# Scan sums spread from turned rows by ones on two row halves, and experts' outputs added by token

### What does this kernel compute?

```python
def ssd_chunked(x, dt, a_head, bm, cm):          # two chunks of 128 tokens, 32 heads in 4 groups
    ...
    a_cs = jnp.cumsum(a, axis=-1)
    seg = a_cs[..., :, None] - a_cs[..., None, :]
    causal = jnp.tril(jnp.ones((L, L), dtype=bool))
    decay = jnp.where(causal, jnp.exp(jnp.where(causal, seg, 0.0)), 0.0)
    ...
    return (y_diag + y_off).reshape(b, t, h, p)

def hierarchical_moe(h, ...):                    # 32 experts of width 512, top 2 per token
    ...
    hid = jax.nn.silu(lax.ragged_dot(xs, w_gate, sizes)) * lax.ragged_dot(xs, w_up, sizes)
    out = lax.ragged_dot(hid.astype(xs.dtype), w_down, sizes)
    out = out * weights[order][:, None].astype(out.dtype)
    y = jnp.zeros_like(t).at[tok].add(out.astype(t.dtype))
    return y.reshape(B, S, D)

def second_block(...):
    ...
        x = x + g2[:, None, :] * y_ffn
    return rmsnorm(x, final_g)
```

### What was edited?

In the scan, TensorE turns the running sums of all heads once (each chunk's sums twice over, so that they fill 128 rows), GpSimd multiplies these rows by a pick matrix that keeps one head's row in each block of 128 columns, and two matmuls of ones, one over rows 0 to 63 and one over rows 64 to 127, spread them. For the experts, g2 is spread along the free axis and multiplied into each pair's outputs, which VectorE now reads in both halves; the residual is turned by token before the experts, and the spread has the selection as weights and adds into it by token. The further passes are nested in one branch, and the count is read before the first pass.

```diff
+            with eng.If(n_max > b * CAP):
+                do_pass(b)
+                if b + 1 < NPASS:
+                    further_passes(eng, n_max, do_pass, b + 1)
...
-                        nc.gpsimd.tensor_copy(abc[:, n % 2, :].rearrange("p (h t) -> p h t", h=4),
-                                              dta[:, h0:h0 + 4].unsqueeze(2).to_broadcast([P, 4, P])
+                    nc.gpsimd.tensor_tensor(v3(seg_rows[:, rnd % 2, :], P),
+                                            acs_rows.unsqueeze(1).to_broadcast([P, 4, P]),
+                                            con("seg_pick")[:, 4 * rnd:4 * rnd + 4].unsqueeze(2).to_broadcast([P, 4, P]),
+                                            ALU.mult).then_inc(sem_("seg_rows"), 1)
...
+            tr(bank[6][:, P:2 * P], acs_twice[:], ident).then_inc(sem_("acs_turned"), 1)
...
-                for j in range(4):
-                    last = mm(bank[4 + n % 2][:, j * P:(j + 1) * P], abc[:, n % 2, j * P:(j + 1) * P], upper,
-                              start=True, stop=True)
+                for c in range(TT):
+                    rows_c = slice(c * 64, (c + 1) * 64)
+                    mm(bank[4 + c][:], ones[rows_c, :], seg_rows[rows_c, rnd % 2, :], start=True, stop=True
+                       ).then_inc(sem_("seg_done"), 1)
...
+            for half in range(2):
+                mm(bank[4 + half][:, 0:512], ones, g2_diag[:, half * 512:(half + 1) * 512], start=True,
+                   stop=True).then_inc(sem_("g2_done"), 1)
...
+            for c in range(TT):
+                pe.wait_ge(sem_("part_ready"), c + 1)
+                for half in range(2):
+                    for k in range(4):
+                        last = tr(bank[2 * c + half][:, k * P:(k + 1) * P], resid[:, 4 * half + k, c * P:(c + 1) * P],
+                                  ident)
+                    last.then_inc(sem_("rtok_done"), 1)
...
+            pe.wait_ge(sem_("rtok_read"), 4)
...
-                    for m in range(2):
-                        j = 2 * q + m
-                        last = mm(b[:, m, :], oute[:, r, j * P:(j + 1) * P], selT[:, r, :],
-                                  start=True, stop=True)
-                    last.then_inc(sem_("spread_done"), 1)
+                    mm(bank[6 + q % 2][:], selT[:, r, c * P:(c + 1) * P], oute[:, r, half * 512:(half + 1) * 512],
+                       start=True, stop=True).then_inc(sem_("spread_done"), 1)
...
-            moe_pass(0)
             pe.wait_ge(sem_("counted"), 1)
             n_max = pe.value_load(cnt_i[0:1, 0:1], min_val=0, max_val=T)
-            for b in range(1, NPASS):
-                with pe.If(n_max > b * CAP):
-                    moe_pass(b)
-
-            for half in range(2):
-                pe.wait_ge(sem_("x_final"), 4 * half + 4)
-                for c in range(TT):
-                    for k in range(4):
-                        last = tr(bank[2 * c + half][:, k * P:(k + 1) * P], resid[:, half * 4 + k, c * P:(c + 1) * P], ident)
-                    last.then_inc(sem_("xT_done"), 1)
+            moe_pass(0)
+            further_passes(pe, n_max, moe_pass)
...
-            def read_first_half(r, v):
-                act.wait_ge(sem_("down_used"), v + 1)
-                f(oute[:, r, 0:512], bank[4][:], ACT.Copy).then_inc(sem_("oute_ready"), 1)
...
+            f(rsum[:, 2:3], ones[:, 0:1], ACT.Sqrt)
+            act.wait_ge(sem_("x_final"), 1)
+            f(oute[:, 0, :], r_tok[:, 0, :], ACT.Square, accum_out=ssum[:, 0:1]).then_inc(sem_("out_sq"), 1)
...
-            def read_second_half(r, v):
-                dve.wait_ge(sem_("down_used"), v + 1)
-                V.tensor_copy(oute[:, r, 512:D], bank[5][:]).then_inc(sem_("oute_ready"), 1)
+            def read_out(r, v):
+                for half, done in enumerate(("down_half", "down_used")):
+                    dve.wait_ge(sem_(done), v + 1)
+                    tt(oute[:, r, half * 512:(half + 1) * 512], bank[4 + half][:], g2_row[:, half * 512:(half + 1) * 512],
+                       ALU.mult).then_inc(sem_("oute_ready"), 1)
...
-            for k in range(KD):
-                stt(resid[:, k, :], yacc[:, k, :], mod[:, 40 + k:41 + k], resid[:, k, :], ALU.mult,
-                    ALU.add).then_inc(sem_("x_final"), 1)
...
+            stt(oute[:, 1, :], r_tok[:, 1, :], 1.0, r_tok[:, 1, :], ALU.mult, ALU.mult,
+                accum_out=ssum[:, 1:2]).then_inc(sem_("out_sq"), 1)
```

More of the change, by code:

```diff
@@ L71 @@
 CONSTS = [("ident", P), ("upper", P), ("before", P), ("ones", P), ("swap", P), ("ssm_mask", P), ("att_mask", 2 * T),
-          ("cos", T), ("sin", T), ("slot", CAP), ("place", EP)]
+          ("cos", T), ("sin", T), ("slot", CAP), ("place", EP), ("seg_pick", 32)]
 def offsets(table):
@@ L184, in program @@
         xds = v3(carve(region, 2 * 8 * HD), 8 * HD)
-        abc = v3(sc1_t[:, 0:1024], 512)
+        seg_rows = v3(sc1_t[:, 0:1024], 512)
         ein = v3(sc1_t[:, 1024:2048], 512)
@@ L218, in program @@
         xe = v3(sc2_t[:], KD * 2 * CAP)
-        yacc = scr1
+        r_tok = v3(sc1_t[:], D)
+        g2_diag = sc1_t[:, 0:D]
+        g2_row = resid_t[:, 0:D]
         wsel = v3(stat[:], 2 * TT * CAP)
@@ L236, in program @@
         gs1, gs2, g1h = sb("gs1", 8), sb("gs2", 8), sb("g1h", 8)
-        acs = sb("acs", 64)
+        acs, acs_twice = sb("acs", 64), sb("acs_twice", 128)
         lamp = sb("lamp", 128)
@@ L251, in program @@
         dt_rows = rt[:, 14 * TT:14 * TT + T]
+        acs_rows = rt[:, 512:640]
         logit_rows = stat[:, 2 * T:3 * T]
@@ L351, in program, with further_passes @@
         NPASS = T // CAP
+        def further_passes(eng, n_max, do_pass, b=1):
+            with eng.If(n_max > b * CAP):
+                do_pass(b)
+                if b + 1 < NPASS:
+                    further_passes(eng, n_max, do_pass, b + 1)
+                    eng.sem_inc(sem_("passes_done"), 1)
         block = ctx.enter_context(nc.Block())
@@ L489, in rest, with more @@
                 refill(0, NPAIR - 1, v + NPAIR - 1, gates=False)
-            rest(0)
             sp.wait_ge(sem_("counted"), 1)
             n_max = sp.value_load(cnt_i[0:1, 0:1], min_val=0, max_val=T)
-            for b in range(1, NPASS):
[L495 to L499, removed]
+            rest(0)
+            def more(b):
+                sp.wait_ge(sem_("gate_used"), b * NPAIR)
+                load_gates(0, 0)
+                refill(1, 0, b * NPAIR)
+                rest(b * NPAIR)
+            further_passes(sp, n_max, more)
             for c in range(TT):
@@ L511, in _ @@
             nc.gpsimd.memset(glu_v[:, :, 0:CK - 1], 0.0).then_inc(sem_("padded"), 1)
-            n = 0
             pool.wait_ge(sem_("decay_ready"), 1)
+            pool.wait_ge(sem_("acs_rows"), 1)
             for g in range(G):
@@ L623, in norm @@
                         last = mm(bank[7][:, 0:T], ones, part, start=i == 0, stop=i == 2)
-                    last.then_inc(sem_(p + "_sum"), 1)
+                    last.then_inc(sem_("norm_sum"), 1)
                 for k in range(KD):
@@ L668, in _ @@
             mm(bank[6][:, 2 * H:3 * H], ones, dta[:, 0:H], start=True, stop=True).then_inc(sem_("acs_done"), 1)
-            for u in range(2):
-                unit_halves("glu", u, hT)
+            unit_halves("glu", 0, hT)
+            pe.wait_ge(sem_("decay_diff"), 1)
+            tr(bank[6][:, P:2 * P], acs_twice[:], ident).then_inc(sem_("acs_turned"), 1)
+            unit_halves("glu", 1, hT)
             pe.wait_ge(sem_("xbc_ready"), 12)
@@ L681, in _, with seg @@
                 last.then_inc(tile_done, 1)
[L683 to L687, removed]
-                for j in range(4):
-                    last = mm(bank[4 + n % 2][:, j * P:(j + 1) * P], abc[:, n % 2, j * P:(j + 1) * P], upper,
-                              start=True, stop=True)
-                last.then_inc(sem_("seg_done"), 1)
+            def seg(rnd):
+                pe.wait_ge(sem_("seg_rows"), rnd + 1)
+                if rnd:
+                    pe.wait_ge(sem_("seg_masked"), 2 * rnd)
+                for c in range(TT):
+                    rows_c = slice(c * 64, (c + 1) * 64)
+                    mm(bank[4 + c][:], ones[rows_c, :], seg_rows[rows_c, rnd % 2, :], start=True, stop=True
+                       ).then_inc(sem_("seg_done"), 1)
             order = [(g, hf, c) for g in range(G) for hf in range(2) for c in range(TT)]
@@ L711, in _ @@
                        stop=True).then_inc(sem_("state_done"), 1)
-                seg(2 * rnd)
-                seg(2 * rnd + 1)
+                seg(rnd)
                 (unit_halves if name == "glu" else unit_512)(name, u, hT)
@@ L751, in _ @@
             pe.wait_ge(sem_("cn_part"), 1)
-            mm(bank[7][:, 0:T], ones, scr2[:, 0, :], start=True, stop=True).then_inc(sem_("cn_sum"), 1)
+            mm(bank[7][:, 0:T], ones, scr2[:, 0, :], start=True, stop=True).then_inc(sem_("norm_sum"), 1)
             def cn_squares():
@@ L879, in _ @@
```

(104 more changed lines are left out.)

13 lines of the change are left out of this document (4 added, 9 removed).

### What did one profiled run look like?

The page is one execution under the profiler, slowest core; times in us unless marked ns, Lnnn a source line. Parts: engine busy times, 40 slices in busy tenths (PEclk is TensorE's granted clock), DMA queues, the critical chain, the costliest instruction groups (busy, mean ns, idle before and its releaser), DMA issues.

```text
span 1451.3 us, 18299 instructions
## 1 busy us (share of the span) xinstructions
PE 1360.8 (94%) x6948; PEld 974.3 (67%) x6948; DVE 610.1 (42%) x1271; ACT 237.4 (16%) x437; POOL 56.7 (4%) x59
## 2 busy tenths in 40 slices
PE   6999999999989999996998999769999999999994
PEld 4888888888878888885865778644444443444442
DVE  2662388998335777504024444342122121321212
ACT  1321133211112000002102340221111111101111
POOL 0001001200001111000000000010000000000000
PEclk9999999999999999999999999979999999999997
DMA  5445333335366887858333333449999999999960
GB/s 194 174 132 158 116 116 117 117 116 174 125 207 243 298 300 257 250 159 348 112 121 116 113 120 117 182 171 429 427 429 428 429 428 429 428 428 429 428 270 33
DMA packets 118109, 350.76 MB, mean 242 GB/s; under 512 B 5152, under 2 KB 66592, under 8 KB 105760
## 3 DMA queue, kind: packets, MB, share of 16 engines
q1 hardware_dynamic: 115824, 348.69, 62.7%
q10 hardware_dynamic: 2224, 1.23, 0.3%
HBM read 348.86 MB, written 1.05 MB: 241 GB/s over the span
## 4 chain that ended last, share of the span: by engine, by line
PE 86%; DMA 7%; DVE 5%; issue 1%; ACT 1%; SPq 0%; DVEq 0%; ACTq 0%
PE bank L591 43%; PE bank L935 18%; DMA arena<-in_w_up 6%; PE bank L780 5%; PE bank L980 4%; PE bank L860 4%; PE bank L917 2%; PE bank L802 2%; PE bank L630 1%; PE bank L689 1%; PE bank L726 1%; PE bank L818 1%; DVE stat L1325 0%; DVE scratch L1813 0%; DMA arena<-in_x 0%
## 5 line engine op out<-in xcount | busy, mean ns | idle before, releaser
L591 PE MATMUL bank<-hT,dense 128*128 128x256 f32 x2112 | 463.5, 382 | 7.9 <-ACT hT L1041 7.9
L591 PEld LDWEIGHTS bank<-hT,dense 128*128 128x128 f32 x2112 | 403.4, 192 | 64.4 <-issue 9.2
L935 PE MATMUL bank<-arena,scratch 128*64 128x512 f32 x768 | 168.2, 594 | 5.5 <-DMA arena<-in_w_up 4.1
L591 PE MATMUL bank<-arena,dense 128*128 128x256 f32 x768 | 167.8, 381 | 0.0
L591 PEld LDWEIGHTS bank<-arena,dense 128*128 128x128 f32 x768 | 146.9, 191 | 20.6 <-issue 0.3
L935 PEld LDWEIGHTS bank<-arena,scratch 128*64 128x64 f32 x768 | 57.1, 137 | 111.5 <-issue 111.5
L935 PE MATMUL bank<-arena,hT 128*64 128x512 f32 x512 | 113.4, 595 | 0.0
L1820 DVE TENSOR_TENSOR hT<-hT,bank 128x512 f32<-128x512 f32 x16 | 16.6, 1039 | 219.6 <-PE bank L935 219.6
L1417 DVE SCALAR_TENSOR_TENSOR arena<-arena,par 128x256 f32<-128x256 f32 x240 | 98.8, 490 | 0.0
L935 PEld LDWEIGHTS bank<-arena,hT 128*64 128x64 f32 x512 | 35.4, 137 | 66.1 <-issue 63.9
L780 PE MATMUL bank<-region,dense 128*128 128x256 f32 x352 | 76.1, 379 | 0.0
(11 more groups left out here) (271 smaller groups left out, 1003.5 us busy)
## 6 DMA issues: line engine op xcount, KB each, us to landing
arena<-in_w_up SPq DMA_DIRECT2D x32, 2048.0 KB, 17.2
arena<-in_w_down SPq DMA_DIRECT2D x32, 2048.0 KB, 14.9
dense<-in_w_in SPq DMA_DIRECT2D x24, 2048.0 KB, 7.8
arena<-in_w_gate SPq DMA_DIRECT2D x16, 2048.0 KB, 12.5
dense<-in_w_gate SPq DMA_DIRECT2D x16, 2048.0 KB, 18.0
arena<-in_w_ada SPq DMA_DIRECT2D x12, 2048.0 KB, 8.2
dense<-in_w_ffn_up SPq DMA_DIRECT2D x22, 1024.0 KB, 7.5
dense<-in_w_ffn_down SPq DMA_DIRECT2D x8, 1408.0 KB, 7.1
```

Of the source, the lines that this page charges most:

```text
L591: last = mm(dst, chunk(k, m), src[:, k, :], start=k == 0, stop=k == k_n - 1)
L935: last = mm(dst[e * CAP:(e + 1) * CAP, :], tokens(k, e), w[e][:, k, :], start=k == 0, stop=k == k_n - 1)
```

### How long did it take before?

| what | value |
|---|---|
| time, median of three | 1449.48 us (1446.59 to 1449.53) |
| profiled execution, its time and its span | 1453.21 us, span 1451.3 us |
| TensorE, VectorE, ScalarE, GpSimd busy | 1360.8, 610.1, 237.4, 56.7 us |
| loads while the experts run (1000 to 1300 us) | 427 to 429 GB/s, engines' share 1.00 to 1.01 |
| one turn of the experts' loop, first to second first gate matmul | 961.72 to 1019.51 us: 57.8 us |
| the same later, from one wait for a load to the next | 1091.84 to 1150.60 us: 58.8 us |
| VectorE's scaling of the scan's output (L1493) starts | 311.99 us; the last gate unit before its reader starts at 298.89 us and lasts 13.8 us |
| ScalarE's last square (L1292) and its load of the square root's table (L1295), on the ending chain | 0.69 and 1.28 us |
| VectorE, multiply with running total of 128x1024 from SBUF (L1577) | 1339 ns |
| first gather (L917) starts | 955.46 us |
| last reciprocal of the final norm (L1871) | 1445.87 us |

### What happened to the run time?

The edit saved 1.2% of the run time.

| | before | changed |
|---|---|---|
| median of the runs | 1449.51 us (1446.59 to 1451.13, 4 runs) | 1432.61 us (1430.67 to 1434.69, 4 runs) |
| span of the profiled execution | 1451.3 us | 1432.0 us |

The ratio is 0.9881, with a 95% interval of 0.9863 to 0.9898: the change made the kernel 16.9 us faster by the medians.

The account below looks back on a forecast made before the run. TensorE was taken to bound the scan and, with the load queue, the experts, with a serial tail setting the end: 1449.5 - 12.9 (tail) - 3 (scan) + 1.9 (later load start) = 1435.5 us, range 1430 to 1441.

Parts of the forecast that it names:

- the serial ending after the last expert: After the last running-sum addition near 1427.8 us: removing most of the serial tail gains 12.9 us, all on the ending chain.
- the branches: In the ending: nesting leaves one jump instead of two long ones, removing a last untaken branch of 2.38 us.
- the sum by token: In the ending: eight scaled additions (3.27 us), the wait for TensorE (2.80) and the turn of the sum (3.69) go.
- the table load: In the ending, after 0.7 us of squaring: a late load of 1.28 us goes; new VectorE squaring costs about 1.3 us.
- 2.80 us until TensorE starts: In the ending, between the eight scaled additions and the turn of the sum: a 2.80 us wait, counted as gained.
- The scan: Eight rounds with cheaper spreading: 3 us counted, since VectorE had only 0.7 us to spare when scaling the output.
- TensorE's saving: In the scan: the faster spreading gives 5 us on TensorE over eight rounds, of which only 3 were counted.
- the estimate of 1.3: Each scan round's spreading: about 1.3 us instead of 1.98, with four 512-column instructions on two overlapping row halves.
- The experts: The loop should not move: per two pairs the load queue takes 58.8 us; only its start comes later, by 1.9 us.
- the two multiplying reads of VectorE: Experts' loop, strongest way to end slower: delaying TensorE 3 us in each of eight turns gives 1459 us; slower 0.02.
- The count: Ahead of the first gather: TensorE's read of the count, with its register load, starts the load stream 1.9 us later.
- 57.7 us for a turn on TensorE: Experts' loop: TensorE needed 57.7 us per two pairs, against 58.8 us for the load queue.

### Why was the prediction right, and where its steps missed?

The forecast was 1435.5 us with a range of 1430 to 1441; 1432.6 us was measured. The direction and the place were right: the main cause is the serial ending after the last expert, which went from 28.1 to 14.3 us, 13.8 of the 19.3 us between the two profiled executions, because untaken branches and the turn of the summed outputs left it. The forecast for it was 12.9 us. Its steps fared less evenly than its total.

**The ending, by parts: the sum right, the shares wrong.** The forecast gave the branches 2.4 us and the sum by token, with the table load moved early, the rest. With the scan's change alone the kernel took 1447.4 us and its ending 28.5 us; with nested branches and the early count added, and the sum by channels and its turn kept, 1438.7 us and 20.05 us; with everything, 14.3 us. So, in this order, some 8.5 us belong to the branches with the early count, and 5.75 to the sum by token with the table load. In the other order the branches are worth less: put back flat into the changed kernel, with no turn behind them, they lengthened the ending by 5.5 us (19.9 against 14.4). The failed step is the reading of "2.80 us until TensorE starts" as part of the turn. It was the end of TensorE's own walk to the turn, 12.84 us from its last spread, over a read of the count and three untaken branches (which of the two held it longer was not parted); it also kept the turn from starting after four of VectorE's eight additions. With the branches nested and the count read early it started 0.04 us after the fourth. That the total came near in spite of this was no merit of the shares: the change removed both the walk and the turn, so it did not matter to which of them the 2.8 us were put.

**Passes that do not run still cost their jump.** In the chain of waits of the kernel before, the last two of VectorE's three branches cost 2.59 and 2.38 us; with the scan's change alone 2.37 and 3.62 us. None of the passes ran: each branch jumped over the code of one. The first of the three cost 0.51 us in both. The one nested branch, which jumps over all three passes, cost 3.01 us in the changed kernel. In the 16 us after the last expert of the kernel before, the instruction queues moved nine packets; in the 11 us after it of the changed kernel, four. The page "Runtime: NRT & Kernel Launch" of the Trainium skill, section "Instruction fetch mechanics", says that a taken branch to a target outside the two pages held forces a fetch of that page before execution goes on. The trace agrees as far as it goes: instruction packets move in these gaps, six of them 0.10 MB together, some 16 KB each. Which engine each packet served, and how much of a gap is the fetch, is not shown. Put back one after the other in the changed kernel, the three branches made it 5.7 us slower on the same chip (1439.4 against 1433.7 us), with VectorE's gap at 5.67 us instead of 2.62; where the 2.4 us behind VectorE's last multiplication come from stays open.

**The scan: 3 us forecast, about 5 measured.** TensorE's saving was forecast as 5 us, and VectorE, which scales the scan's output for the next projection, was taken to allow only 3, because it began its scaling 0.7 us before TensorE wanted it. With the scan's change alone that scaling began at 305.77 us instead of 311.99 and TensorE waited for nothing there; the next unit came 4.9 us earlier. VectorE's rounds start when TensorE's spread is done, so most of its slack moved with TensorE. The spread itself fell from 1.98 to 1.06 us, below the estimate of 1.3: four instructions of 512 columns on 64 rows each. TensorE still gained no more than some 5 us in the eight rounds, since the dense unit behind each spread took 14.01 us where it took 13.82 before. The page "TensorEngine Tiling (Array Packing)" of the Trainium skill, section "When to Use Tiling", names a contraction of up to 64 rows as the case for two row tiles. The trace agrees that the two halves overlap. Of the changed kernel's timeline, the spread of g2 over 128 rows and one spread of the scan over two times 64 rows, each four instructions of 512 columns:

```profile
921.51 1.88 PE L899 MATMUL bank<-scratch,con 128*128 128x512 f32 x4
157.33 1.13 PE L705 MATMUL bank<-scratch,con 64*128 64x512 f32 x4
```

So most of the gain is the overlap, 1.88 to 1.13 us, and not the smaller number of instructions: the sixteen full-height ones took 1.98 us for as many columns.

**The experts: unmoved, and started late by 2.5 us.** The loop kept its 58.8 us per turn, bound by the loads, and the two multiplying reads of VectorE cost nothing visible: TensorE waited 0.8 us for them in all. The count held back the first gather by 2.46 us where 1.9 was forecast. The mis-sized term is TensorE's read of the count: the forecast left 0.5 us for it, for which no row stood, and from the end of the write to TensorE's first matmul it took 1.05 us. The forecast's 57.7 us for a turn on TensorE is 57.8 in the rows, which changes nothing. Moving TensorE's read of the count behind the first pass brought the gather and everything after it up by that much; the time, 1431.0 us, is not clear of the changed kernel's by its interval.

**A gain that was not seen.** The two matmuls that spread g2 run in a wait of TensorE ahead of the router. In the kernel before, the granted clock was 0.50 from 933 to 935 us and the sixteen router matmuls took 5.25 us; in the changed kernel it stayed at 1.00 and they took 3.62. With the two matmuls moved behind the router's the granted clock was 0.50 again, the sixteen took 6.23 us and the kernel 1435.95 us, not clear of the changed kernel's time by its interval. The traces carry this point: 3.61 or 3.62 us in all four kernels with the two matmuls there, 5.25 to 6.55 in the four without. So a term of 1.6 to 2.6 us was missing, about what the early count took. The page "TensorE: Matmul & The Clock Gate" of the Trainium skill, section "What's actually happening", says that the throttled state is the default and activity releases it. Its two levels, 1.2 and 2.4 GHz, are the 0.50 and 1.00 seen here.

The forecast was 2.9 us above the measured median. Against the two profiled executions, which lie 2.4 us further apart than the medians, it fell 5.3 us short (14.0 forecast, 19.3 measured): 0.9 in the ending, 2.2 in the scan, 1.7 between the scan and the last norm (1.3 of it in one projection at a higher granted clock, which no edit touched), and 1.6 in the router's clock; less 0.6 too little for the count and 0.6 lost between the first gather and the last spread, where nothing was forecast. So part of the nearness is luck: terms that were missing or too small on both sides took 1.2 us off each other.

### What carries over to other kernels?

Several branches in a row over long code cost each engine its own walk, even if no pass behind them runs; nest them so that the usual case jumps once, and look in the idle time of every engine of the ending, since the slowest walk can stand behind another engine's work on the chain. Do not read a branch's operand early on the engine whose first instruction starts a bandwidth-bound stream: here that cost 2.46 us. What the early read brings on the other engines was not measured by itself. A serial ending is worth more than any equal piece of a loop that the loads bind: of the work moved out of it, the residual's turn and g2's spread went into waits and cost nothing there.

### What did the runs show of the hardware that was not expected?

- A branch over one pass of the experts' code, none of which ran, held VectorE for 2.3 to 3.6 us, except the first of three in a row, which took 0.51 us; a single branch over all three passes took 2.8 to 3.0 us.
- Two matmuls of 512 columns in a wait of 4 us kept TensorE's granted clock at 1.00 instead of 0.50 for the sixteen matmuls after it: 3.62 us against 5.25 to 6.55 in the four kernels without them there.
- The clock also falls where nothing was edited. Behind the same wait ahead of the last projection it was 0.50 in the kernel before and 1.00 at the same work of the changed one:

```profile
869.00:871.00 2.00, 2.00 (x7) 1.55 (x6) 0.92 (x2) 1.05 (x1) 0.00 (x0) 0.50 0.80 328
863.00:865.00 2.00, 2.00 (x11) 1.75 (x10) 1.29 (x2) 0.67 (x1) 0.00 (x0) 1.00 1.05 426
```

That made 1.3 us between the two profiled executions (56.52 against 55.25 us for the same 256 instructions). All seven traced kernels with the new scan had 55.25 us there, so the earlier arrival may have a part in it; one trace of each kernel does not settle that. Elsewhere it went the other way: sixteen unedited matmuls of the norm behind the scan took 3.73 us in the kernel before and with the scan's change alone, and 5.42 us in the six other kernels.
